# Quarter-wise modulation and gate sums moved beside the first head's projection, in a bidirectional hybrid layer on 8 cores

**Profile.** How to read it: one execution, slowest core, us unless ns; L and a number is a source line. 1 busy time by engine, 2 the same in 40 slices (tenths; PEclk the granted TensorE clock), 3 DMA queues, 4 the chain that set the end, 5 groups by cost and what they waited for, 6 DMA issues and landing times.

```text
span 2891.0 us, 40046 instructions; the slowest of 8 cores (2879.9 to 2891.5 us)
## 1 busy us (share of the span) xinstructions
PE 2297.2 (79%) x12610; PEld 1246.7 (43%) x12610; DVE 1295.5 (45%) x3438; ACT 894.4 (31%) x2113; POOL 474.5 (16%) x784
## 2 busy tenths in 40 slices
PE   2167777777777777788988648699999776999996
PEld 0153454545454545455533213244444332444442
DVE  3003666666666666666677872422100334221003
ACT  1023545454545454545344421311100023111000
POOL 1101322222222222222100001011111110111110
PEclk8558767676767676769788759799999987999998
DMA  8922344444243434343532208399898984998885
GB/s 197 172 34 42 65 70 60 68 57 70 57 70 58 69 59 69 61 68 63 89 59 56 48 15 175 66 153 153 147 150 150 177 170 75 152 149 151 151 150 126
DMA packets 126823, 287.07 MB, mean 99 GB/s; under 512 B 11520, under 2 KB 59904, under 8 KB 126624
## 3 DMA queue, kind: packets, MB, share of 16 engines
q0 software_dynamic: 63504, 230.91, 48.7%
q1 hardware_dynamic: 63120, 53.61, 7.7%
HBM read 498.43 MB, written 16.92 MB: 178 GB/s over the span
## 4 chain that ended last, share of the span: by engine, by line
PE 64%; DVE 18%; issue 7%; ACT 5%; DMA 5%; DVEq 0%; SPq 0%; POOL 0%; ACTq 0%; POOLq 0%
PE ps_f L1400 34%; PE ps_f L699 9%; PE ps_i L835 5%; PE ps_j L844 3%; DMA wb<-w_ada 3%; PE ps_j L841 2%; DVE chr L1182 2%; DVE chp L1180 2%; DVE oo L1127 2%; DMA x<-xT 2%; PE ps_s L797 1%; DVE sab L1113 1%; PE ps_s L796 1%; PE ps_k L1379 1%; DVE sa L1114 1%
## 5 line engine op out<-in xcount | busy, mean ns | idle before, releaser
L699 PE MATMUL ps_f<-hT,wb 128*128 128x512 bf16 x1792 | 478.3, 407 | 1.7 <-DVE emf L590 1.0
L1400 PE MATMUL ps_f<-h,wb 128*128 128x512 bf16 x2048 | 445.4, 381 | 31.1 <-ACT h L1440 31.1
L1400 PE MATMUL ps_f<-rt,wb 128*128 128x512 bf16 x2048 | 446.9, 379 | 3.4 <-DVE rt L1477 3.4
L1400 PEld LDWEIGHTS ps_f<-h,wb 128*128 128x128 bf16 x2048 | 201.0, 98 | 275.6 <-issue 36.2
L1400 PEld LDWEIGHTS ps_f<-rt,wb 128*128 128x128 bf16 x2048 | 200.3, 98 | 245.5 <-issue 4.3
L1370 POOL DMA_DIRECT2D wb<-w x256 | 135.1, 528 | 849.4 <-PE ps_f L1400 837.6
L898 ACT ACTIVATE chq<-ps_i 128x256 fp32r<-128x256 f32 x320 | 122.2, 382 | 452.7 <-PE ps_i L835 452.7
L1477 DVE TENSOR_TENSOR rt<-rl 128x512 bf16<-128x512 f32 x128 | 88.7, 693 | 361.8 <-ACT rl L1446 361.8
L699 PEld LDWEIGHTS ps_f<-hT,wb 128*128 128x128 bf16 x1792 | 165.5, 104 | 167.7 <-issue 38.3
L835 PE MATMUL ps_i<-chq,chp 128*128 128x128 f32 x512 | 141.4, 368 | 105.8 <-DVE chr L1182 54.7
L1481 DVE COPY ft<-ps_f 128x512 f32<-128x512 f32 x32 | 22.1, 691 | 428.2 <-PE ps_f L1400 428.2
(11 more groups left out here) (282 smaller groups left out, 3612.3 us busy)
## 6 DMA issues: line engine op xcount, KB each, us to landing
wb<-w POOLq DMA_DIRECT2D x256, 512.0 KB, 6.5
wb<-w_ada POOLq DMA_DIRECT2D x96, 512.0 KB, 8.5
wb<-w_in POOLq DMA_DIRECT2D x56, 512.0 KB, 6.2
bc<-scr_fm SPq DMA_DIRECT2D x128, 128.0 KB, 6.8
wb<-w_out POOLq DMA_DIRECT2D x32, 512.0 KB, 7.6
x<-xT SPq DMA_DIRECT2D x4, 2048.0 KB, 37.4
x<-xT SPq DMA_DIRECT2D x2, 4096.0 KB, 29.4
y<-ft SPq DMA_DIRECT2D x32, 256.0 KB, 2.5
```

The costliest lines, as they stand in the source:

```text
L699: ins = e.matmul(PS[bank][:], wb(i)[:, kc, :], hT[:, kc, tk], start=kc == 0, stop=kc == 15)
L1400: ins = e.matmul(PS[BK[j]][:], wb(i)[:, kc, :], rhs, start=kc == 0 and kq == 0, stop=kc == 15 and (kind != 'w2' or kq == 3))
```

**Old kernel.**

| | before |
|---|---|
| time, median of 3 runs | 2895.11 us (2892.95 to 2896.64) |
| the profiled execution: its time, its span | 2894.28 us, 2891.0 us |
| spans of the cores | 2879.9 to 2891.5 us |
| busy: TensorE (PE), VectorE (DVE) | 2297.2 us (79%), 1295.5 us (45%) |
| busy: ScalarE (ACT), GpSimd (POOL) | 894.4 us (31%), 474.5 us (16%) |
| DMA, mean | 99 GB/s, 287.07 MB |

**Reference program.**

```python
mod = silu(c) @ w_ada + b_ada            # shift1, scale1, gate1, shift2, scale2, gate2
h = rmsnorm(x, pre1) * (1.0 + scale1) + shift1
proj = h @ w_in                          # 7168 wide columns, and 48 narrow ones for the gates
# gates, from the 48 columns
g    = -exp(a_log) * softplus(aa + dt_bias)      # group A, 8 heads x 2 directions
beta = sigmoid(ab)
li   = bi + ibias                                # group B, 4 heads x 2 directions
lf   = log_sigmoid(bf + fbias)
# in each chunk of 64 tokens: cumulative sums of g and lf, and their totals
# group A: gated DeltaNet, 8 heads x 128, forward and backward scans
# group B: mLSTM, 4 heads, forward and backward scans
x = x + gate1 * rmsnorm(concat(ya, yb) @ w_out, post1)
h = rmsnorm(x, pre2) * (1.0 + scale2) + shift2
x = x + gate2 * rmsnorm(square(relu(h @ w1)) @ w2, post2)
```

**Change tried.** The modulation's blocks are fetched in the order of quarters (shift and scale of four feature tiles together), each quarter has its own PSUM bank, and h is made quarter by quarter, even tiles by ScalarE and odd ones by VectorE. The constants are queued after x instead of before it, and the gate weights inside the modulation's stream. The sums over chunks take 4 matmuls over all token tiles at once instead of 80 per-tile ones, and the feature-major copies come from 8 transposes of one packed tile. All gate work behind the gate projection moves into slots -8 to -5 of the mix, and TensorE's waits for its results move from the start of the mix to slot -2. The diff, cut to its core:

```diff
-    w = [(('ada', c), (-100, 0)) for c in range(ADA1)]
+    w = [(('ada', c), (-100, 0)) for g in range(4) for c in list(range(4 * g, 4 * g + 4)) + list(range(16 + 4 * g, 20 + 4 * g))]
...
+    ADAB = ['k', 's0', 's1', 'f2']
...
     def sp_first(e):
         e.dma_start(PR[:], prm).then_inc(sem('prm'), 16)
-        e.dma_start(CF[:], cst).then_inc(sem('cst'), 16)
         for q in range(4):
             e.dma_start(X[:, 4 * q:4 * q + 4, :], xT[512 * q:512 * q + 512, :].rearrange("(k p) n -> p k n", p=128)
                         ).then_inc(sem('x%d' % q), 16)
...
+        e.dma_start(CF[:], cst).then_inc(sem('cst'), 16)
...
-        e.wait_ge(sem('ht'), 16)
-        e.dma_start(GW[:].rearrange("p k n -> p (k n)"), w_gate).then_inc(sem('gw'), 16)
+            if i == 24:
+                e.dma_start(GW[:].rearrange("p k n -> p (k n)"), w_gate).then_inc(sem('gw'), 16)
...
-                ins = e.matmul(PS['k'][:, i:i + 1], wb(i)[:, kc, :], sT[:, kc:kc + 1], start=kc == 0, stop=kc == 15)
+                ins = e.matmul(PS[ADAB[i // 8]][:, i % 8:i % 8 + 1], wb(i)[:, kc, :], sT[:, kc:kc + 1], start=kc == 0, stop=kc == 15)
...
     def act_first(e):
...
-        e.wait_ge(sem('mod1'), 1)
-        for kc in range(16):
-            e.activation(hT[:, kc, :], X[:, kc, :], AF.Identity, scale=a1[:, kc:kc + 1], bias=modT[:, kc:kc + 1]
-                         )._wait_ge(sem('xn'), kc + 1).then_inc(sem('ht'), 1)
...
+        for g in range(4):
+            e.wait_ge(sem('mod1'), g + 1)
+            for kc in (4 * g, 4 * g + 2):
+                e.wait_ge(sem('xn'), kc + 1)
+                e.activation(hT[:, kc, :], X[:, kc, :], AF.Identity, scale=a1[:, kc:kc + 1], bias=modT[:, kc:kc + 1]
+                             ).then_inc(sem('hta'), 1)
...
     def dve_first(e):
...
+        for g in range(4):
+            q, ps = 4 * g, PS[ADAB[g]]
+            e.wait_ge(sem('w_done'), 8 * g + 8)
+            e.tensor_tensor(modT[:, q:q + 4], ps[:, 0:4], par(P_BADA + q, 4), ALU.add)
+            e.tensor_tensor(modT[:, 16 + q:20 + q], ps[:, 4:8], par(P_BADA + 16 + q, 4), ALU.add).then_inc(sem('mod0'), 1)
...
+            for kc in (q + 1, q + 3):
+                e.tensor_scalar(hT[:, kc, :], X[:, kc, :], a1[:, kc:kc + 1], modT[:, kc:kc + 1], ALU.mult, ALU.add
+                                ).then_inc(sem('htd'), 1)
...
+    def pe_gates(e, n, u):
+        if (n, u) == (-8, 5):
+            e.wait_ge(sem('gx'), 1)
+            e.wait_ge(sem('cst'), 16)
+            gl = GL[:].rearrange("p t n -> p (t n)")
+            e.matmul(PS['s1'][:, 0:192], cf('trif'), gl, start=True, stop=True)
+            e.matmul(PS['s1'][:, 192:384], cf('trib'), gl, start=True, stop=True)
+            e.matmul(PS['k'][:, 0:192], cf('onesl'), gl, start=True, stop=True)
+            e.matmul(PS['k'][:, 192:384], cf('onesr'), gl, start=True, stop=True).then_inc(sem('g_ct'), 1)
+        if (n, u) == (-7, 1):
+            e.wait_ge(sem('trx'), 1)
+            e.wait_ge(sem('lnx'), 2)
+            for t in range(NTILE):
+                o = t % 4 * 128
+                ins = e.transpose(PS['i' if t < 4 else 'j'][0:72, o:o + 128], TRX[:, t, :], cf('ident'))
+            ins.then_inc(sem('g_tr'), 1)
+        if (n, u) == (-5, 0):
+            e.wait_ge(sem('xd'), 1)
+            e.matmul(PS['k'][:, 0:32], ONE8[:, 0:128], XD[:].rearrange("r a s -> r (a s)"), start=True, stop=True
+                     ).then_inc(sem('g_em'), 1)
...
+    def dve_gates(e, n, u):
...
+        if (n, u) == (-7, 4):
+            e.wait_ge(sem('g_tr'), 1)
+            for q in range(2):
+                k = slice(512 * q, 512 * q + 512)
+                e.tensor_copy(LFT[:, k], PS['ij'[q]][32:40, :])
+                ins = e.tensor_copy(LIT[:, k], PS['ij'[q]][64:72, :])
...
+                ins = e.tensor_tensor_scan(CUM[:, k], ONE8[:], LFT[:, k], 0.0, ALU.mult, ALU.add)
...
+        if (n, u) == (-6, 4):
+            e.wait_ge(sem('ems'), 1)
+            for q in range(4):
+                ins = e.tensor_scalar(XD[:, :, q], CF[0:8, offs['ident'][0]:offs['ident'][0] + 8], EMS[:, q:q + 1], None, ALU.mult)
+            ins.then_inc(sem('xd'), 1)
...
     def pe_mix(e):
-
-        e.wait_ge(sem('emf'), 1)
         e.wait_ge(sem('idb'), 1)
-        e.wait_ge(sem('dse'), 1)
-        e.wait_ge(sem('scr'), 32)
-        e.wait_ge(sem('st_m'), 16)
+        e.wait_ge(sem('mod1'), 4)
         for n in SLOTS:
+            if n == -2:
+
+                e.wait_ge(sem('emf'), 1)
+                e.wait_ge(sem('dse'), 1)
+                e.wait_ge(sem('scr'), 16)
+                e.wait_ge(sem('st_m'), 16)
             for u in range(8):
+                pe_gates(e, n, u)
```

More of the change, by code:

```diff
@@ L237, in build @@
     scopes.append([])
[L238 to L259, removed]
     GR = [sbs("graw%d" % i, [128, NT], BF16) for i in range(3)]
@@ L272, in build @@
     sbs("gap", [128, 64], F32)
+    scopes.append([])
+    TZ = sbs("tz", [128, NTILE, 40], F32)
+    TG = sbs("tg", [128, NTILE, 40], F32)
+    GL = sbs("gl", [128, NTILE, 24], F32)
+    LI = sbs("li", [128, NTILE, 8], F32)
+    LBT = sbs("lbt", [128, NTILE, 2, 8], F32)
+    CS = sbs("cs", [128, NTILE, 24], F32)
+    TOT = sbs("tot", [128, NTILE, 2, 24], F32)
+    TRX = sbs("trx", [128, NTILE, 72], F32)
+    FM = sbs("fm", [32, NT], F32)
+    LFT = sbs("lft", [8, NT], F32)
+    LIT = sbs("lit", [8, NT], F32)
+    CUM = sbs("cum", [8, NT], F32)
+    VMX = sbs("vmx", [8, NT], F32)
+    ONE8 = sbs("one8", [8, 256], F32)
+    MX4 = sbs("mx4", [8, 4], F32)
+    MF = sbs("mf", [8, 4], F32)
+    EMS = sbs("ems", [8, 4], F32)
+    XD = sbs("xd", [8, 8, 4], F32)
+    sbs("behind_x", [128, 1280], F32)
+    GW = sbs("gw", [128, KC, 48], BF16)
+    close_scope()
     SA = [sbs("sa%d" % d, [128, 128], F32) for d in range(2)]
@@ L413, in pe_first @@
             for kc in range(16):
-                ins = e.matmul(PS['k'][:, i:i + 1], wb(i)[:, kc, :], sT[:, kc:kc + 1], start=kc == 0, stop=kc == 15)
+                ins = e.matmul(PS[ADAB[i // 8]][:, i % 8:i % 8 + 1], wb(i)[:, kc, :], sT[:, kc:kc + 1], start=kc == 0, stop=kc == 15)
             ins.then_inc(sem('w_done'), 1)
         e.wait_ge(sem('gw'), 16)
-        e.wait_ge(sem('ht'), 16)
+        e.wait_ge(sem('hta'), 8)
+        e.wait_ge(sem('htd'), 8)
         for t in range(NTILE):
@@ L422, in pe_first @@
         ins.then_inc(sem('gp'), 1)
-        e.wait_ge(sem('gx'), 1)
-        e.wait_ge(sem('mod1'), 1)
[L425 to L458, removed]
     def act_first(e):
@@ L502, in dve_first @@
         e.tensor_scalar(CWF[:, 1, :], par(P_CW + 48, 24), NFL[:, 0:1], None, ALU.mult)
-        e.wait_ge(sem('cst'), 16)
-        e.tensor_copy(IDB[:], cf('ident')).then_inc(sem('idb'), 1)
         for kc in range(1, 16, 2):
@@ L510, in dve_first @@
             e.tensor_tensor(SQX[1][:], X[:, kc, :], X[:, kc, :], ALU.mult).then_inc(sem('sqd'), 1)
+        e.wait_ge(sem('cst'), 16)
+        e.tensor_copy(IDB[:], cf('ident')).then_inc(sem('idb'), 1)
+        e.wait_ge(sem('nega'), 1)
+        e.tensor_scalar(negA[:], negA[:], -1.0, None, ALU.mult).then_inc(sem('nega2'), 1)
         e.wait_ge(sem('rvx'), 1)
         for kc in range(16):
-            e.tensor_tensor(X[:, kc, :], X[:, kc, :], RVX[:], ALU.mult).then_inc(sem('xn'), 1)
-        e.wait_ge(sem('w_done'), ADA1)
@@ L515, in dve_first @@
[L515 to L522, removed]
@@ L523, in dve_first @@
-        e.memset(ONE8[:], 1.0).then_inc(sem('one8'), 1)
-        e.wait_ge(sem('gp'), 1)
-        e.tensor_tensor(TZ[:, :, 0:16], GPS[:, :, 0:16], pcol(P_GP + 16, P_GP + 32, 8), ALU.add)
-        e.tensor_scalar(TZ[:, :, 16:32], GPS[:, :, 16:32], -1.0, None, ALU.mult)
-        e.tensor_tensor(LB[:, :, 8:16], GPS[:, :, 32:40], pcol(P_GP + 32, P_GP + 40, 8), ALU.add)
-        e.scalar_tensor_tensor(TZ[:, :, 32:40], GPS[:, :, 40:48], -1.0, pcol(P_GP + 40, P_GP + 48, 8),
-                               ALU.mult, ALU.subtract).then_inc(sem('tz'), 1)
@@ L530, in dve_first @@
-        e.wait_ge(sem('tg'), 3)
-        e.scalar_tensor_tensor(TG[:], TZ[:], 0.0, TG[:], ALU.max, ALU.add)._wait_ge(sem('tz'), 1).then_inc(sem('sp'), 1)
-        e.wait_ge(sem('gx0'), 1)
-        e.wait_ge(sem('nega2'), 1)
-        e.wait_ge(sem('sp'), 1)
-        nf = negA[:, 0:8].unsqueeze(1).to_broadcast([128, 8, 8])
-        nb = negA[:, 8:16].unsqueeze(1).to_broadcast([128, 8, 8])
-        for o in (0, 8):
-            e.tensor_tensor(GX[:, :, o:o + 8], TG[:, :, 0:8], nf, ALU.mult)
-            e.tensor_tensor(GX[:, :, 32 + o:40 + o], TG[:, :, 8:16], nb, ALU.mult)
@@ L540, in dve_first @@
-        e.tensor_scalar(GX[:, :, 24:32], TG[:, :, 16:24], -1.0, None, ALU.mult)
-        e.tensor_scalar(GX[:, :, 56:64], TG[:, :, 24:32], -1.0, None, ALU.mult)
-        e.tensor_scalar(LB[:, :, 0:8], TG[:, :, 32:40], -1.0, None, ALU.mult).then_inc(sem('gx'), 1)
-        e.wait_ge(sem('g_ct'), 1)
-        e.tensor_copy(CS[:].rearrange("p t n -> p (t n)"), PS['s1'][:, 0:192])
```

(181 more changed lines are left out.)

**Forecast.** The prediction took the serial opening before the mix, all on the path that sets the end, as the bound: 82 us sooner minus 8 handed back, about 74 us less, giving 2821 us, between 2808 and 2838 us.

**Outcome.** Faster: a run takes 2.6% less time than it did.

The changed kernel takes 2820.61 us (2895.62 us before): 0.974 of the time, 95% interval 0.9721 to 0.9759, or 75.0 us less. In one of the four runs the cores of one half of the chip were granted a lower clock and took 3056.57 us; the median counts such runs, the ratios and intervals leave them out.

The account below looks back on a forecast made before the run.

Parts of the forecast that it names:

- projection starts near 154 us, some 82 us sooner: Opening: with 2.4 us of h and the 4.76 us gate projection left after the last modulation block, head 0's projection starts earlier.
- set about a microsecond for the gate weights' earlier transfer against the constants now behind x: Fetch: gate weights coming earlier cost about a microsecond of transfer, set against the constants now queued behind x.
- handed 8 us back, for gate work beside the projection: Head 0's projection: remaining gate matmuls and TensorE's wait for VectorE return 8 of the 82 us gained.
- The gate matmuls inside the projection: Head 0's projection: 4 matmuls of 192 columns, 8 transposes and one small take about 4 to 5 us, clock low at first.
- The wait of 3 to 4 us, for VectorE's last gate step: Slot -5: TensorE waits for the end of VectorE's copies, scans and following steps between head 0's convolutions; 3 to 4 us allowed.
- the mix stays as it is: After the opening: the mix, over 1,400 us long, and the feed-forward stage stay as they are.
- a clock in the mix that falls enough to stretch it by 5%: Mix: lower granted clock loses the 74 us, time about 2895 us; chance 0.01 within 0.2%, 0.02 slower.

**Why the prediction was right.**

The forecast was 2821 us and the time is 2820.61. The main cause is what it named: the opening ran one thing after another, and the change takes 75.6 us out of the stretch between the last modulation block and the first matmul of head 0's scans (135.8 us before, 60.2 after, means of the cores from the traces). That the two agree to under a microsecond is luck: the runs that enter the ratio lie from 2818.37 to 2821.97 us, and some terms of the sum were off, as told below.

- **Where the 75.6 us come from.** They fall into three parts. From the last block to the gate projection it was 23.0 us before and is 3.5 now, 19.5 less. With h made only after the last block, by ScalarE alone, the stretch grew by 18.2; some 2.3 of these are the four quarters' modulation one after another on VectorE, which the kernel before did not have. So h is worth about 16, and the rest is left for the early gate weights, not tried alone, for which TensorE waited 3.3 us before. From the gate projection to the first scan it was 112.8 us before. With the new gate work run ahead of head 0's projection, where the old one stood, it was 72.7, so the new form of that work alone is worth 40.1. Most of this is the sums: put back alone as 80 small matmuls, in their new place, they made the stretch 30.4 us longer. The rest was not tried alone; the 48 per-tile copies, which 8 transposes replace, took TensorE 13 us before. With the gate work beside the projection instead of ahead of it, it is 56.7 instead of 72.7: the last 16.0.
- **The step "projection starts near 154 us, some 82 us sooner".** It started at 151.8 us, 82.9 us sooner (means of the cores). The forecast had been worked out from the slowest core, whose last block was later than the mean.
- **The step that set about a microsecond for the gate weights' earlier transfer against the constants now behind x.** The last block started at 143.4 us, against 143.9 before. But the constants give nothing to set against it: with them in front of x again the last block came at 147.4 us, beside 146.5 to 147.5 in three other variants on that chip that have x in front. What the gate weights' transfer cost was not measured alone. The Trainium skill, "DMA: Bandwidth & Descriptors", section "Issuing engines are not separate DMA queues", says that transfers started by the scalar, sync or gpsimd engine run on the same 16 DMA engines and interleave; the trace agrees, at a DMA share of 0.96 through the fetch.
- **The step that handed 8 us back, for gate work beside the projection.** It was 6.7 us, and its terms were off both ways. The gate matmuls inside the projection took 2.8 us, not 4 to 5 (four sums 1.30, transposes 0.87, the last one 0.60). The forecast had them at a clock still low, but it was at 1.00 when the projection began; run ahead of the projection, at a granted 0.55, the same sums started 0.64 us apart instead of 0.33. The wait of 3 to 4 us, for VectorE's last gate step, was 4.1 us, and it cost more than itself: on the slowest core the granted clock fell to 0.70 in the 10.6 us behind it, and 32 matmuls took 9.1 us on the mean of the cores instead of 7.07. With the waiting matmul one slot later the time from the projection's start to the first scan shrank by 5.1 us. On the other side, the projection no longer starts at a low clock: its first 125 matmuls took 29.1 us before (mean of the cores), where 7.07 us for 32 would make 27.6, so by this estimate some 1.5 us come back.
- **The step "the mix stays as it is", and its rival, a clock in the mix that falls enough to stretch it by 5%.** From the first to the last chunk matmul of group A it was 1095.8 us before and 1097.5 after, and 1094.1 to 1102.3 us in six further runs of the changed kernel and its variants: no fall in clock that shows. The mean granted clock of the cores was 0.814 to 0.838 after, 0.809 to 0.835 before.

**What to carry to other kernels.**

Before a long stage starts, list the steps that stand behind the last transfer and keep only those that the stage's first instruction reads; the rest can run beside it, at the price of what it adds to the in-order engines. Look for many tiny fp32 matmuls: here merging 80 into 4 was worth 30.4 us, more than hiding the whole remaining gate chain (16.0). Place an instruction that waits for another engine behind the point where its input is due: here a hole of 4.1 us on TensorE cost its own length and some 2 us of matmuls at a low clock behind it.

**What the runs showed of the hardware.**

TensorE's clock fell while TensorE had no gap. Behind projections at a granted 1.00, 80 fp32 matmuls of 4 to 8 columns, each recorded as two instructions with loads of 128 x 128 weights, ran 0.22 us apart at first and 0.43 us apart once the clock had gone to 0.50, the lower of its two levels, with TensorE 10.00 us busy in each 10 us. Back in projections of 512 columns it returned to 1.00 (195 to 200 us). So a busy TensorE in the profile does not mean a high clock. The Trainium skill, "TensorE: Matmul & The Clock Gate", section "Part 1: The HAM clock gate", tells of two states, half and full, where activity releases the throttle; the two levels agree with these rows (0.50 and 1.00), while the fall under full busy time is something to set beside it.

In the fetch the clock did not matter. Two stretches from 50 to 141 us of the changed kernel, of core 0 and of core 6:

```profile
50.00:141.00 91.00, 18.63 (x501) 15.64 (x500) 25.48 (x34) 11.44 (x13) 16.82 (x31) 0.52 0.97 157
...
50.00:141.00 91.00, 18.62 (x485) 15.40 (x484) 25.49 (x34) 11.57 (x13) 16.46 (x31) 1.00 0.98 156
```

One core is granted 0.52 and the other 1.00, TensorE's busy times are the same (18.63 and 18.62 us of 91), and the core at the higher clock is not earlier: core 6 starts its last block at 145.4 us, core 0 at 143.7. Both wait for the DMA engines, at a share of 0.98 and 0.97.
